# Down projections by seven half-token products per 2x2 square of tiles, in two feed-forward blocks and two squared-ReLU MLPs

## What was changed

The hidden chunks of a down projection are taken in parts of 8, and all parts but the last (the last 8 of 24, of 32 in the first MLP, the last 16 of 32 in the second) use Strassen's scheme in seven products (the form with few additions). A group covers four output chunks and eight hidden chunks. Its tiles form 2x2 squares, two output chunks by two hidden chunks, and the 512 tokens are cut in halves: for each of seven weight operands, a slab of eight tiles, 24 matmuls stream 256 columns. Four of the seven weight slabs are sums that VectorE makes from the four loaded slabs; ScalarE and GpSimd split all seven. A group with the plain scheme has four slabs and 96 matmuls of 512 columns. In all there are 18 groups: 8 in the feed-forward blocks, 6 in the first MLP and 4 in the second. VectorE also forms the sums of the hidden halves and adds each product in halves to `hT`, with one PSUM region used by more than one product in turn. The first up chunk of the next part is computed between the up products and the down products of a part. While these stages run, the ring of loaded slabs has six places, three of them in `pbuf`. The 470 loaded slabs stay as they are in number.

```diff
+WIDE = 6
+NETWORK = ((0, 8), (8, 16), (16, 24))
+MIXED = (((0, 8), (8, 16), (16, 24), (24, 32)), ((0, 8), (8, 16), (16, 32)))
...
+PRODUCTS = ("a11", "s1", "a12", "s2", "s4", "s3", "a22")
+REGION = {"a11": 0, "s1": 1, "s2": 2, "a12": 0, "s3": 2, "s4": 1, "a22": 2}
+OPERAND = {"a11": 0, "s1": 1, "a12": 2, "s4": 3, "s2": 4, "s3": 5, "a22": 6}
...
+        sum_slots = [pt[:, i // 2, 2 * (i % 2):2 * (i % 2) + 2, :].rearrange("p a b -> p (a b)") for i in range(4)]
...
+        def put_group(key, name, layer, c0, k0):
+            close_slab()
+            n11, n21, n22, n12 = (new_raw() for i in range(4))
+            for n, k1, f in ((n11, 0, 0), (n21, 0, 1), (n22, 1, 1), (n12, 1, 0)):
+                for p in range(2):
+                    for i in range(4):
+                        c = c0 + P * (2 * p + f)
+                        pieces.append((n, P * (4 * p + i), P, (name, (layer,), P * (k0 + 2 * i + k1), [(c, c + P)])))
+            parts = {"a11": ("raw", n11), "s1": ("sum", 0), "s2": ("sum", 1), "a12": ("raw", n12), "s3": ("sum", 2),
+                     "s4": ("sum", 3), "a22": ("raw", n22)}
+            for m in PRODUCTS:
+                w = place[key, m] = new_split(parts[m])
+                opens[(key, m), 0] = [w]
+                if m[0] == "s":
+                    i = parts[m][1]
+                    sum_of[w] = (key, m, {"s1": (n21, n22), "s2": (None, n11), "s3": (n11, n21), "s4": (None, n12)}[m])
+                    sum_before[w], last_in_sum[i] = last_in_sum[i], w
+            freed[n11] = [(w_low, place[key, "a11"]), (added, (key, "s3"))]
+            freed[n21] = [(added, (key, "s3"))]
+            freed[n22] = [(added, (key, "s1")), (w_low, place[key, "a22"])]
+            freed[n12] = [(w_low, place[key, "a12"]), (added, (key, "s4"))]
...
+        def in_turn(parts):
+            steps = []
+            for i, (c0, c1) in enumerate(parts):
+                steps += [("up", i, c) for c in range(c0 + (i > 0), c1)]
+                if i + 1 < len(parts):
+                    steps.append(("up", i + 1, c1))
+                steps.append(("down", i, None))
+            return steps
...
+            def group_of_products(key, name, layer, c0, k0, inner):
+                if (key, "a11") not in place:
+                    put_group(key, name, layer, c0, k0)
+                kind, L = key[0], key[1]
+                for m in PRODUCTS:
+                    w, q = place[key, m], OPERAND[m]
+                    T.wait_ge(w_low, w)
+                    for p in range(2):
+                        bank = 3 * p + REGION[m]
+                        o = banks[bank][:, 0:256]
+                        if m in ("a11", "s1", "s2"):
+                            wait_bank(bank)
+                        elif m == "a12":
+                            T.wait_ge(resid, (key, "a11", p))
+                        elif m == "s3":
+                            T.wait_ge(resid, (key, "s2", p))
+                        elif m == "s4":
+                            T.wait_ge(resid, (key, "s1", p))
+                        else:
+                            T.wait_ge(resid, (key, "s3", p))
+                        for i in range(4):
+                            c = inner + 2 * i
+                            if q < 2:
+                                T.wait_ge(low, ("hid_a", kind, L, c))
+                            elif q < 4:
+                                T.wait_ge(low, ("hid_b", kind, L, c + 1))
+                            else:
+                                T.wait_ge(low, ("hid_e", kind, L, c + 1))
+                            tile = slice(P * (4 * p + i), P * (4 * p + i) + P)
+                            wh, wl = w_hi[:, w % NPAIR, tile], w_lo[:, w % NPAIR, tile]
+                            which, at = ("a", 256 * q) if q < 2 else ("b", 256 * q - 512) if q < 4 else ("e", 256 * q - 1024)
+                            rh, rl = (part[:, at:at + 256] for part in hidden(c, which))
+                            first = m in ("a11", "s1", "s2") and i == 0
+                            more = m not in ("a11", "s1", "s2")
+                            pe.matmul(o, wh, rh, start=first, stop=False, skip_group_check=more)
+                            pe.matmul(o, wh, rl, start=False, stop=False, skip_group_check=more)
+                            last = pe.matmul(o, wl, rh, start=False, stop=(i == 3), skip_group_check=more)
+                        last.then_inc(*product.tick((key, m, p), *([("slab", w)] if p else [])))
+                for p in range(2):
+                    free[3 * p] = (resid, (key, "a12", p))
+                    free[3 * p + 1] = (resid, (key, "s4", p))
+                    free[3 * p + 2] = (resid, (key, "a22", p))
...
             def network(L, m):
-                for part in range(2):
-                    for c in range(12 * part, 12 * part + 12):
+                at_slab["ring"], at_slab["since"] = WIDE, len(raw_slot)
+                at_slab["guard"] = [] if L else [(turned, ("first", 31, 0))]
+                for what, part, c in in_turn(NETWORK):
+                    if what == "up":
                         for half in range(2):
                             bank = (2 * c + half) % 6
                             first = c == 0 and half == 0
@@ -719,12 +855,16 @@
                             free[bank] = (taps, ("up", L, c, half))
                             if first and m != 1:
                                 root(m)
-                    for o in range(8):
-                        bank = (0, 1, 2, 3)[o % 4]
-                        linear(bank, ("down", L, part, o), mat("ffn_w_down", L, P * o, 24)[12 * part:12 * part + 12],
-                               [hi_lo(hid, k) for k in range(12)],
-                               lambda k: T.wait_ge(low, ("hid", L, 12 * part + k)))
-                        free[bank] = (resid, ("down", L, part, o))
+                    elif part < 2:
+                        for g in range(2):
+                            group_of_products(("down", L, part, g), "ffn_w_down", L, 512 * g, 8 * part, 8 * part)
+                    else:
+                        for o in range(8):
+                            bank = (0, 1, 2, 3)[o % 4]
+                            linear(bank, ("down", L, 2, o), mat("ffn_w_down", L, P * o, 24)[16:24],
+                                   [plain_hidden(k) for k in range(8)], lambda k: T.wait_ge(low, ("hid", L, 16 + k)))
+                            free[bank] = (resid, ("down", L, 2, o))
+                at_slab["ring"] = NRAW
...
             def slab_high(n):
-                A.wait_ge(l_slab[n % NRAW], n)
+                kind, i = sources[n]
+                if kind == "raw":
+                    A.wait_ge(l_slab[raw_slot[i]], i)
+                else:
+                    A.wait_ge(added, sum_of[n][0:2])
                 if n >= NPAIR:
                     A.wait_ge(product, ("slab", n - NPAIR))
-                ac.activation(w_hi[:, n % NPAIR, :], raw[:, n % NRAW, :], ACT.Copy).then_inc(*w_high.tick(n))
+                ac.activation(w_hi[:, n % NPAIR, :], whole(n), ACT.Copy).then_inc(*w_high.tick(n))
...
+            def pair_high(kind, L, c, b):
+                if c % 2 == 0:
+                    A.wait_ge(vec, ("t1", kind, L, c))
+                    take_high(hidden(c, "a")[0], b, ("hid_a", kind, L, c))
+                else:
+                    A.wait_ge(vec, ("t2", kind, L, c))
+                    take_high(hidden(c, "b")[0], b, ("hid_b", kind, L, c))
+                    A.wait_ge(vec, ("t4", kind, L, c))
+                    take_high(hidden(c, "e")[0], extra, ("hid_e", kind, L, c))
+            def group_weights(key, between):
+                for f in PRODUCTS:
+                    weights((key, f))
+                    if f in between:
+                        between[f]()
...
+            sums_done = {"n": 0}
+            def slab_sums(upto):
+                while sums_done["n"] < min(upto, len(sources)):
+                    w = sums_done["n"]
+                    sums_done["n"] += 1
+                    if w not in sum_of:
+                        continue
+                    key, f, raws = sum_of[w]
+                    for n in raws:
+                        if n is not None:
+                            V.wait_ge(l_slab[raw_slot[n]], n)
+                    if sum_before[w] is not None:
+                        V.wait_ge(w_low, sum_before[w])
+                    if f in ("s2", "s4"):
+                        V.wait_ge(added, (key, "s1" if f == "s2" else "s2"))
+                    a, b = (sum_slots[sources[w][1] // 2 if n is None else 0] if n is None else raw_slots[raw_slot[n]] for n in raws)
+                    ve.tensor_tensor(whole(w), a, b, ALU.add).then_inc(*added.tick((key, f)))
+            def sums_for(group):
+                slab_sums(opens[group, 0][-1] + NPAIR + 2)
+            def pair_difference(kind, L, c, b):
+                first, second = slice(0, 256), slice(256, 512)
```

(142 more changed lines are left out.)

172 lines of the change are left out of this document (116 added, 56 removed).

## The computation

```python
def conv_ffn(x, w_up, conv_w, conv_b, w_down):
    u = causal_depthwise_conv(x @ w_up.astype(x.dtype), conv_w, conv_b)
    g, val = jnp.split(u, [FFN_DIM], axis=-1)
    return (jax.nn.gelu(g) * val) @ w_down.astype(x.dtype)
...
def first_block(x, ...):
    h = x
    for layer in range(DEPTH):
...
        h = h + conv_ffn(rms_norm(h, ffn_norm[layer]), ffn_w_up[layer], ffn_conv_w[layer],
                         ffn_conv_b[layer], ffn_w_down[layer])
    return h
```

## Baseline

| quantity | before |
|---|---|
| time, median of three runs | 2783.36 us (2783.21 to 2783.36) |
| the profiled execution, its span | 2781.7 us |
| TensorE busy | 2765.4 us, 99% |
| VectorE busy | 1256.4 us, 45% |
| ScalarE busy | 1246.5 us, 45% |
| GpSimd busy | 1225.9 us, 44% |
| mean granted TensorE clock | 0.999 |
| share of the chain that ended last on TensorE | 95% |
| HBM read | 254.95 MB |

### Its profile

The page is one execution under the profiler, slowest core; times in us unless marked ns, Lnnn a source line. Parts: engine busy times, 40 slices in busy tenths (PEclk is TensorE's granted clock), DMA queues, the critical chain, the costliest instruction groups (busy, mean ns, idle before and its releaser), DMA issues.

```text
span 2781.7 us, 32569 instructions
## 1 busy us (share of the span) xinstructions
PE 2765.4 (99%) x12993; PEld 2261.2 (81%) x12993; DVE 1256.4 (45%) x2112; ACT 1246.5 (45%) x1823; POOL 1225.9 (44%) x545
## 2 busy tenths in 40 slices
PE   9999999999999999999999999999999999999999
PEld 8876888888888888887778888888877778888887
DVE  4676551544675525337666432021266674420112
ACT  4665442444864334334774343143345844442332
POOL 4222444444554444443455444444434564444443
PEclk9999999999999999999999999999999999999999
DMA  4222333333333323332222333333332223333332
GB/s 153 92 69 61 92 100 97 99 98 98 91 98 92 105 91 99 98 100 88 72 76 84 99 99 99 93 96 99 106 92 75 63 91 93 97 99 99 95 95 83
DMA packets 75879, 259.27 MB, mean 93 GB/s; under 512 B 9984, under 2 KB 12032, under 8 KB 75728
## 3 DMA queue, kind: packets, MB, share of 16 engines
q1 hardware_dynamic: 74432, 256.13, 29.9%
q10 hardware_dynamic: 1296, 1.05, 0.1%
HBM read 254.95 MB, written 2.13 MB: 92 GB/s over the span
## 4 chain that ended last, share of the span: by engine, by line
PE 95%; DVE 2%; ACT 1%; issue 1%; DMA 0%; POOL 0%; SPq 0%; DVEq 0%; ACTq 0%
PE ps L470 28%; PE ps L471 28%; PE ps L472 28%; PE ps L546 2%; PE ps L577 2%; PE ps L560 1%; PE ps L603 1%; PE ps L604 1%; PE ps L605 1%; PE ps L526 1%; PE ps L527 1%; PE ps L528 1%; ACT pbuf L1070 0%; PE ps L481 0%; ACT w_hi L1010 0%
## 5 line engine op out<-in xcount | busy, mean ns | idle before, releaser
L2182 POOL TENSOR_TENSOR w_lo<-raw,w_hi 128x1024 fp32r<-128x1024 f32 x469 | 1131.0, 2414 | 1476.2 <-ACT w_hi L1010 1476.0
L470 PE MATMUL ps<-xs,w_hi 128*128 128x512 f32 x2176 | 859.4, 395 | 1.6 <-DVE xs L1529 1.6
L471 PE MATMUL ps<-xs,w_hi 128*128 128x512 f32 x2176 | 847.1, 389 | 0.0
L472 PE MATMUL ps<-xs,w_lo 128*128 128x512 f32 x2176 | 847.0, 389 | 0.0
L1010 ACT ACTIVATE w_hi<-raw 128x1024 fp32r<-128x1024 f32 x470 | 494.6, 1054 | 626.5 <-PE ps L472 589.7
L470 PE MATMUL ps<-hid,w_hi 128*128 128x512 f32 x1300 | 508.3, 391 | 0.0
L472 PE MATMUL ps<-hid,w_lo 128*128 128x512 f32 x1300 | 506.0, 389 | 0.0
L471 PE MATMUL ps<-hid,w_hi 128*128 128x512 f32 x1300 | 505.9, 389 | 0.0
L470 PEld LDWEIGHTS ps<-xs,w_hi 128*128 128x128 f32 x2176 | 408.6, 188 | 95.5 <-issue 7.8
L471 PEld LDWEIGHTS ps<-xs,w_hi 128*128 128x128 f32 x2176 | 408.7, 188 | 87.1 <-issue 3.8
L472 PEld LDWEIGHTS ps<-xs,w_lo 128*128 128x128 f32 x2176 | 408.5, 188 | 85.6
(11 more groups left out here) (249 smaller groups left out, 2625.7 us busy)
## 6 DMA issues: line engine op xcount, KB each, us to landing
raw<-in_weights SPq DMA_DIRECT2D x470, 512.0 KB, 3.5
btab<-in_rel SPq DMA_DIRECT2D x8, 256.0 KB, 3.8
hT<-in_x SPq DMA_DIRECT2D x3, 512.0 KB, 7.1
btab<-in_heads SPq DMA_DIRECT2D x6, 256.0 KB, 4.0
tmp<-in_heads SPq DMA_DIRECT2D x6, 256.0 KB, 4.0
out<-tmp SPq DMA_DIRECT2D x8, 128.0 KB, 1.8
out<-tmp ACTq DMA_DIRECT2D x8, 128.0 KB, 1.8
common<-in_fixed SPq DMA_DIRECT2D x1, 642.0 KB, 10.6
```

Of the source, the lines that this page charges most:

```text
L470: pe.matmul(banks[bank][:], wh, rh, start=(k == 0), stop=False)
L471: pe.matmul(banks[bank][:], wh, rl, start=False, stop=False)
L472: last = pe.matmul(banks[bank][:], wl, rh, start=False, stop=(k == len(specs) - 1))
L2182: gp.tensor_tensor(w_lo[:, n % NPAIR, :], raw[:, n % NRAW, :], w_hi[:, n % NPAIR, :].bitcast(F32), ALU.subtract).then_inc(*w_low.tick(n))
```

## Measured

| | before | after |
|---|---|---|
| time, median | 2783.28 us | 2811.94 us (2808.88 to 2813.63) |
| span of the profiled execution | 2781.7 us | 2811.8 us |
| mean granted TensorE clock | 0.999 | 0.991 |

The account below looks back on a forecast made before the run. The prediction took TensorE, busy for 99% of the span, to bound the kernel. Its stream would fall by 29.7 us to 2753.7 us, and 6 us of new waits made 2760 us, range 2752 to 2774 us.

Parts of the forecast that it names:

- The stream of TensorE: In the 18 groups: 168 matmuls at 0.1196 us replace 96 at 0.2265 us, 1.65 us less per group, 29.7 us in all.
- the helpers fit: In the groups: GpSimd needs 16.8 of 20.1 us; high and low parts, 3.5 us, fit within two slabs, 5.7 us.
- VectorE's four sums: In each group: four weight sums cost 4.9 us, priced by one 128x1024 VectorE subtraction of 1.23 us.
- VectorE's whole load: In each group: the sums with some 16 half additions were estimated at 12 of 20.1 us.
- the 2753.7 us reckoned without waits: Whole kernel: the time if 18 groups save 29.7 us of TensorE's stream and nothing waits.
- The starts of parts: At 9 Strassen parts: VectorE's extra up chunk and first sums may cost 0.5 us each.
- The last hidden chunk of a feed-forward block: Wanted 4.8 us after its up product instead of 7.5, with a chain of about 6 us: 1 us, twice.
- The priced waits: New waits at the last hidden chunks and the starts of the 9 Strassen parts, together 6 us.
- The rival named in the prediction: In the groups: a late pair or sum makes slabs take 3.5 instead of 2.87 us, 126 times: 2833 us; slower, chance 0.08.

## Afterwards

### Why the prediction was wrong

The forecast was 2760 us (2752 to 2774), and the kernel took 2811.9: slower than before by 1.0%.

**The stream of TensorE was right.** The step said that 96 matmuls of 512 columns at 0.2265 us give way to 168 of 256 at 0.1196 us, 1.65 us less per group and 29.7 us in all. The pace after is the same 0.12 us. A pair of groups took 40.3 us, with 40.2 forecast, wherever nothing waited: in the MLPs, once the weight sums no longer met GpSimd. The kernel with each weight sum replaced by two additions with a PSUM operand, the side calculations left out and the engines' work put in another order took 2767.4 us, 16 less than before. It does not compute the network, so it shows the stream's worth and not a gain that was had.

**The step that failed is that the helpers fit.** The step added up each engine by itself: GpSimd 16.8 of 20.1 us per group, VectorE's four sums 4.9 us at 1.23 us each. That price came from one VectorE subtraction at the start of the kernel, with GpSimd at rest. Next to GpSimd's low parts a sum took 1.2 to 3.4 us (1.94 on average) and the low part of a sum's slab 2.9 instead of 2.4 us. VectorE's whole load, put at 12 us of a group's 20.1, was 13 to 20 in the changed kernel and 12.5 in an MLP with the sums on a PSUM operand. The times show turns, not a slower rate: a sum that began at 372.57 ended at 375.60, about its own 1.1 us after GpSimd's low part had ended, and the next low part took 1 us more. VectorE's additions with one operand in PSUM took 0.68 us whatever GpSimd did. The Trainium skill, "SBUF — State Buffer", section "Who interferes with whom", says that a VectorE instruction with two inputs in SBUF contends with a GpSimd instruction that reads SBUF, that the first one holds the shared ports for its whole length, and that one with at most one SBUF input, outside the two-port modes, does not contend. The traces agree: the sums fall under that rule and were lengthened, and the PSUM form does not and was not. What the two engines need in turn has to be added up: seven low parts of 2.40 and four sums of 1.22 are 21.7 us for a group whose products take 20.1. That is an estimate from these rows, 43.4 us for a pair; the MLP pairs took 42.5 to 44.3 us and one 40.8. The trace of the kernel before had the sign of it, in a short operation of the softplus whose longest case took 2.38 us and its usual one 0.17 (duration ns min/median/max):

```profile
L1772 DVE SCALAR_TENSOR_TENSOR spb<-spb x7: 166/169/2383, 410.6 to 418.4; 128x8 f32<-128x8 f32 x7
```

**This is the main cause, and its size is measured.** Replacing each sum by two VectorE additions with one operand in PSUM, 1.36 us in all, took the time from 2811.9 to 2786.1 us, 25.8 us of the 58.2 between the change and the 2753.7 us reckoned without waits: less than half of it, but the largest part that one edit gave back, and nearly all of the 28.7 us by which the change was slower than before. Cutting the sums to 16 columns gave 24.0 us. With VectorE's work in another order and the side calculations left out, the same replacement gave 18.6 us, and with ScalarE's order changed too 22.8. In the MLPs nearly all excess went with it (pairs of 42.5 to 44.3 us became 40.3 to 41.1, the third had 40.8 from the start).

**The starts of parts were priced at 0.5 us each, and in the feed-forward blocks TensorE waited 5 to 9 us at each.** The step had the extra up chunk and the sums in mind, but not the line in which VectorE works. A part's third product, a12, goes into the PSUM bank of the first and waits for the first one's additions, which stand behind the whole treatment of the extra chunk's second half; in each block's second part, where the extra chunk is number 16, the first product itself waits for that chunk's bank. The trace shows waits of 4.7 us and more at all four feed-forward parts. In the MLPs, where the extra chunk needs one step of VectorE and one of ScalarE, the same starts cost at most 1.4 us without the exclusion.

**Two side calculations were overlooked.** The softplus of the recurrence (6 us of VectorE, 2 of them one 128x8 operation that stood beside a low part) stood right ahead of the additions in the first block, and the rotary angles (about 10 us) between the two groups in the second. In the old kernel TensorE waited for neither. Here the waits were 8.7 and about 7 us. Moved into the up products, the first and third pair fell from 51.6 and 56.8 to 47.7 and 46.7 us, but the whole only to 2806.9: there, too, the helpers were full, and 7.4 us of new waits for low parts came.

**The clock added to each long wait.** Nothing of this was in the sum. Where TensorE had been idle for some us, the granted clock fell from 1.0 to 0.5, from 2.4 to 1.2 GHz; in the first pair 23 matmuls ran in 5 us instead of 44. The mean granted clock was 0.90, 0.93, 0.85 and 0.93 in the feed-forward pairs, about 40 us at half clock together (twice the missing share times the length), part of it idle. In the MLP pairs it was 1.00, but for one with a wait of 2.4 us and 0.96. By the distances between the starts of matmuls, the four feed-forward pairs lost 32 us to waits and 10 us to work at half pace, 2 us for a wait of 5. The stream of 256-column matmuls does not lower it: 40.3 us of it without a wait ran at 1.00. In the Trainium skill, "TensorE: Matmul & The Clock Gate", section "HAM oscillation — how this bites in real kernels", idle gaps between bursts of matmuls are what brings the clock down; the trace agrees, with 0.50 in the wait of 8.7 us and behind it.

**The smaller terms.** The last hidden chunk of a feed-forward block, priced at 1 us twice, cost 0.6 us twice. The priced waits, 2 and 4.5 us, make 6.5 and not 6, which changes nothing. The rival named in the prediction, a late pair or sum that uses up the lead, had the direction and the kind of cause; it made high and low part run one after the other in all 126 slabs (2833 us), while the traces show waits at starts of parts and a few in their middle.

**What stays open.** With the exclusion gone from the sums, the side calculations left out and the extra chunk's steps put later on VectorE and ScalarE, the kernel takes 2767.4 us and not 2754. Most of the rest lies in the four feed-forward pairs (172.3 us for 160.8), as one wait of about 2 us for a low part in each and some half clock behind it in two. Its timeline shows the next high part again behind a step of the extra chunk on ScalarE; that this is all of it was not shown. VectorE's operations on two SBUF operands that are no sums still meet GpSimd there (one of 0.69 us took 2.16), and what that costs was not measured. Nor was it measured apart what VectorE's order and what the two side calculations cost: with the additions taken earlier and the side calculations left out, and full sums, the time fell by 17.5 us.

### What to carry to other kernels

Before work is moved from TensorE to VectorE, add up what VectorE and GpSimd can't do at the same time: operations with two SBUF inputs beside GpSimd's, not each engine's busy share, and look in the old trace for short operations that now and then take as long as one of GpSimd's. Take prices from rows where both engines are at work. Where one engine's result frees a PSUM region for the next product, look at all that stands ahead of it in that engine's line, one-time calculations included; here a wait of 5 us cost some 2 us more at half clock. Moving such a calculation helps only into a stretch where the helpers have room.

### What the runs showed of the hardware

- VectorE's 128x1024 addition of two SBUF operands took 1.22 us alone and up to 3.43 us beside GpSimd's subtraction of 2.40 us, which itself went up to 3.4 us; the same amount as two 512-column additions with a PSUM operand took 2 x 0.68 us with GpSimd at work.
- VectorE operations on 8 columns, `tensor_scalar` from SBUF to SBUF, took 2.3 to 2.4 us instead of 0.16 while GpSimd made a low part: a short operation can stand for as long as a whole long one.
- Matmuls with a weight load each went on at 0.12 us for 256 columns through whole pairs of groups, 336 in 40.3 us, with the clock at 1.00.
